# Softplus of lambda behind the second quad's evictions, layer 1's conditioning slices one tile later, and the last output columns turned ahead, in a two-layer hybrid trunk

**Profile.** The page is one execution under the profiler, slowest core; times in us unless marked ns, Lnnn a source line. Parts: engine busy times, 40 slices in busy tenths (PEclk is TensorE's granted clock), DMA queues, the critical chain, the costliest instruction groups (busy, mean ns, idle before and its releaser), DMA issues.

```text
span 1350.7 us, 23566 instructions
## 1 busy us (share of the span) xinstructions
PE 1316.6 (97%) x9683; PEld 1251.8 (93%) x9683; DVE 711.9 (53%) x1259; ACT 475.8 (35%) x631; POOL 47.6 (4%) x94
## 2 busy tenths in 40 slices
PE   5989999999999999999999999999999999999998
PEld 3778888899999999999999788999999999999997
DVE  4472673675544543554487158468554454254545
ACT  5423552363222221232354157236322232133231
POOL 3000000000000000000010000000000000000001
PEclk7999999999999999999999999999999999999999
DMA  9645566522222212222243545312222222222212
GB/s 296 210 147 171 199 205 213 172 79 79 78 94 93 92 64 94 79 77 93 66 140 109 186 171 190 125 63 94 79 79 94 93 81 75 94 68 88 93 33 95
DMA packets 115837, 157.10 MB, mean 116 GB/s; under 512 B 3543, under 2 KB 108984, under 8 KB 110645
## 3 DMA queue, kind: packets, MB, share of 16 engines
q1 hardware_dynamic: 108413, 112.55, 25.5%
q0 software_dynamic: 7168, 43.47, 9.4%
q10 hardware_dynamic: 184, 0.06, 0.0%
HBM read 153.08 MB, written 2.99 MB: 116 GB/s over the span
## 4 chain that ended last, share of the span: by engine, by line
PE 90%; DVE 4%; DMA 3%; ACT 1%; issue 1%; SPq 0%; POOLq 0%; DVEq 0%; ACTq 0%
PE ps L377 25%; PE ps L379 24%; PE ps L378 24%; PE ps L396 4%; PE ps L397 4%; PE ps L398 4%; PE ps L443 3%; DMA ada_w<-in_w_ada 2%; PE ps L608 1%; DMA ada_first<-in_w_ada 1%; DVE w_lo L986 1%; PE ps L454 1%; PE ps L563 1%; DVE norm_lo L996 0%; DVE work L1054 0%
## 5 line engine op out<-in xcount | busy, mean ns | idle before, releaser
L377 PE MATMUL ps<-norm_hi,w_hi 128*128 128x288 f32 x1792 | 534.1, 298 | 3.5 <-ACT work L839 3.5
L378 PE MATMUL ps<-norm_lo,w_hi 128*128 128x288 f32 x1792 | 529.5, 295 | 0.0
L379 PE MATMUL ps<-norm_hi,w_lo 128*128 128x288 f32 x1792 | 527.7, 294 | 0.0
L377 PEld LDWEIGHTS ps<-norm_hi,w_hi 128*128 128x128 f32 x1792 | 336.7, 188 | 22.1 <-issue 21.2
L379 PEld LDWEIGHTS ps<-norm_hi,w_lo 128*128 128x128 f32 x1792 | 338.4, 189 | 0.0
L378 PEld LDWEIGHTS ps<-norm_lo,w_hi 128*128 128x128 f32 x1792 | 337.4, 188 | 0.0
L986 DVE TENSOR_TENSOR w_lo<-w_raw,w_hi 128x2048 fp32r<-128x2048 f32 x91 | 208.4, 2290 | 85.4 <-ACT w_hi L695 85.2
L695 ACT ACTIVATE w_hi<-w_raw 128x2048 fp32r<-128x2048 f32 x91 | 173.8, 1910 | 141.5 <-PE ps L379 137.2
L377 PE MATMUL ps<-mid_hi,w_hi 128*128 128x288 f32 x704 | 209.2, 297 | 0.0
L378 PE MATMUL ps<-mid_lo,w_hi 128*128 128x288 f32 x704 | 207.7, 295 | 0.0
L379 PE MATMUL ps<-mid_hi,w_lo 128*128 128x288 f32 x704 | 207.0, 294 | 0.0
(11 more groups left out here) (212 smaller groups left out, 1377.8 us busy)
## 6 DMA issues: line engine op xcount, KB each, us to landing
w_raw<-in_ffn_w_up SPq DMA_DIRECT2D x44, 1024.0 KB, 5.0
ada_w<-in_w_ada POOLq DMA_DIRECT2D x40, 1024.0 KB, 5.2
w_raw<-in_w_in SPq DMA_DIRECT2D x20, 1024.0 KB, 5.1
w_raw<-in_ffn_w_down SPq DMA_DIRECT2D x16, 1024.0 KB, 5.1
ada_first<-in_w_ada SPq DMA_DIRECT2D x8, 1024.0 KB, 11.6
w_raw<-in_w_out SPq DMA_DIRECT2D x8, 1024.0 KB, 5.4
w_raw<-in_ffn_w_down SPq DMA_DIRECT2D x8, 768.0 KB, 4.7
work<-in_x_prompt SPq DMA_DIRECT2D x4, 512.0 KB, 6.1
```

The costliest lines, as they stand in the source:

```text
L377: T.matmul(out, WH[:, r, k, c:c + P], xh[:, k, h, :], start=start, stop=False)
L378: T.matmul(out, WH[:, r, k, c:c + P], xl[:, k, h, :], start=False, stop=False)
L379: last = T.matmul(out, WL[:, r, k, c:c + P], xh[:, k, h, :], start=False, stop=stop)
```

**Starting point.**

- median of 3 runs: 1350.42 us
- the profiled execution's own time: 1352.37 us
- its span: 1350.7 us
- TensorE matmul busy: 1316.6 us, 97%
- TensorE weight load busy: 1251.8 us, 93%
- VectorE busy: 711.9 us, 53%
- ScalarE busy: 475.8 us, 35%
- GpSimd busy: 47.6 us, 4%
- DMA over the span: 157.10 MB, mean 116 GB/s
- chain that ended last, by engine: PE 90%, DVE 4%, DMA 3%, ACT 1%, issue 1%

**Task.**

```python
mod = silu(c) @ w_ada + b_ada                      # conditioning, 6 * 1024 columns
sh1, sc1, g1, sh2, sc2, g2 = split(mod, 6)
hn = rmsnorm(x, norm1_g) * (1 + sc1) + sh1
xl, gl, bs, cs, hs = split(hn @ w_in, 5)           # five parts of 512 columns
xc = causal_conv(xl, st_lc, lru_conv_w) + lru_conv_b
r, ig = sigmoid(block_diag(xc, lru_wa, lru_ba)), sigmoid(block_diag(xc, lru_wx, lru_bx))
log_a = -8.0 * r * softplus(-lru_lambda)           # the softplus of lambda
h_seq = scan(a=exp(log_a), b=sqrt(-expm1(2 * log_a)) * ig * xc)
mix = concat(h_seq * gelu(gl), bs * causal_conv(cs * hs, st_sc, sc_conv_w)) @ w_out
x = x + g1 * mix
u, v = split((rmsnorm(x, norm2_g) * (1 + sc2) + sh2) @ ffn_w_up, 2)
x = x + g2 * ((gelu(causal_conv(u, st_fc, ffn_conv_w)) * v) @ ffn_w_down)
...
y = rmsnorm(x, final_g)                            # after the last layer
```

**Modification.** Five things are moved; no arithmetic is added or taken away, but for the order. On ScalarE, layer 0's copies of layer 1's vectors and the first part of the softplus (absolute value, exponential) come behind the evictions of tiles 4 to 7 and the split of pair 4; on VectorE the rest of the softplus comes behind the splits of pairs 4 and 5. In layer 1 the conditioning slices run after tiles 4, 5, 7, 8, ..., 20 in place of 4, 5, 6, ..., 19, and the two turns, copies and modulations of layer 1 come later to match. The loads of layer 1's small vectors on GpSimd's queue are issued once the last of the first conditioning blocks has landed. At the end, 14 of the 16 turns for output rows 3 and 4 come ahead of the last statistics, which use another PSUM bank; row 4 uses banks 4 and 5.

```diff
-        def stat_bank(h):
-            return PS[:, B_R + h, 400:406]
+        def stat_bank(m, h):
+            return PS[:, 2 if m == 2 * L + 1 and h else B_R + h, 400:406]
...
-        Y_BANK = [6, 4, 6, 0, 2, 6]
+        Y_BANK = [6, 4, 6, 0, 4, 6]
... (gpsimd)
-            for l in range(1, L):
-                vectors(pool, l, slice(None), v_in[l])
             nc.gpsimd.memset(BLK[:], 0.0).then_inc(pool_step, 1)
...
             pool.wait_ge(pool_step, 2)
             pool.wait_ge(first_full[3], 32)
+            for l in range(1, L):
+                vectors(pool, l, slice(None), v_in[l])
... (tensor)
+            def y_part(j, ks):
+
+                i, h, t0, w = token_tiles()[Y_ORDER[j]]
+                for k in ks:
+                    last = T.transpose(PS[0:w, Y_BANK[j] + k // 4, (k % 4) * P:(k % 4 + 1) * P], X[:, k, h, t0:t0 + w], IDN[:])
+                return last
...
+                late = 0 if l < L - 1 else 1
...
                 def slice_after(t):
 
-                    i, k = (t - 4) // 8, (t - 4) % 8
+                    if late and t == 6:
+                        return
+                    n = t - 4 - (late if t > 6 else 0)
+                    i, k = n // 8, n % 8
...
-                    if t in (12, 20):
-                        if t == 12:
-                            pe.wait_ge(gate_read, l * 8 + 4)
-                        ada_turn(l * 3 + (2 if t == 12 else 3))
+                    if t == 12 + 2 * late:
+                        pe.wait_ge(gate_read, l * 8 + 4 + 2 * late)
+                        ada_turn(l * 3 + 2)
+                    if t == 20 + late:
+                        ada_turn(l * 3 + 3)
                     slice_after(t)
...
-                            if c == 2:
+                            if c == 2 + late:
                                 pe.wait_ge(mod_ready, l * 3 + 2)
...
+            pe.wait_ge(psum_free[0], read(L - 1, T_DN[2] + KX - 2))
+            pe.wait_ge(x_ready, L * 24 - 1)
+            y_part(3, range(KX - 1))
+            pe.wait_ge(y_rows, 2)
+            y_part(4, range(KX - 1))
+            norm_stats(L * 2 + 1, 1)
+            for j in (3, 4):
+                y_part(j, [KX - 1]).then_inc(y_cols, 1)
             pe.wait_ge(y_rows, 3)
-            norm_stats(L * 2 + 1, 1)
-            for j in (3, 4, 5):
-                y_tile(j)
+            y_tile(5)
... (scalar)
                 split(l, 3)
+                act.wait_ge(ns_stored, l + 1)
+                for c in range(KH):
+                    act.wait_ge(tile_done, done(l, T_CS + c))
+                    A(pp(Z[c]), pr(slot(c % 2)), ACT.Copy)
+                    A(sp4(Z[c]), sm(slot(c % 2)), ACT.Copy).then_inc(psum_free[c % 2], 1)
+                    if c == 1:
+                        split(l, 4)
                 if l == 0:
                     act.wait_ge(v_cols, 3)
                     A(VEC[:, 1, 0:366], PS[:, B_R, 0:366], ACT.Copy).then_inc(v_ready, 1)
...
                     A(SMALL[:, 88:96], SMALL[:, 80:88], ACT.Exp, scale=-1.0).then_inc(lam_e, 1)
-                act.wait_ge(ns_stored, l + 1)
-                for c in range(KH):
... (the same loop, taken out here)
                 split(l, 5)
...
                 split(l, 6)
-                ada_rows(l * 3 + 2)
+                if l < L - 1:
+                    ada_rows(l * 3 + 2)
                 gates(1)
                 root(1)
                 split(l, 7)
+                if l == L - 1:
+                    ada_rows(l * 3 + 2)
...
-                ada_rows(l * 3 + 3)
+                if l < L - 1:
+                    ada_rows(l * 3 + 3)
                 split(l, 11)
+                if l == L - 1:
+                    ada_rows(l * 3 + 3)
... (vector)
                 split(l, 3)
-                if l == 0:
-                    softplus()
                 dve.wait_ge(ns_stored, l + 1)
...
                 split(l, 4)
                 split(l, 5)
+                if l == 0:
+                    softplus()
...
-                modulation(l * 3 + 2, 16, CUR[:, 16:32])
+                if l < L - 1:
+                    modulation(l * 3 + 2, 16, CUR[:, 16:32])
...
                 sc_product(2)
+                if l == L - 1:
+                    modulation(l * 3 + 2, 16, CUR[:, 16:32])
...
-                    if m == 0:
+                    if m == (0 if l < L - 1 else 2):
                         modulation(l * 3 + 3, 32, CUR[:, 32:48])
...
-                    else:
+                    if m:
                         sum_square(l * 2, m - 1)
```

More of the change, by code:

```diff
@@ L478, in norm_stats @@
                 for t0, w, c in half_tiles(h):
-                    last = T.matmul(stat_bank(h)[0:w, c:c + 1], acc_of(h)[:, t0:t0 + w], AVG[:, 0:1],
+                    last = T.matmul(stat_bank(m, h)[0:w, c:c + 1], acc_of(h)[:, t0:t0 + w], AVG[:, 0:1],
                                     start=True, stop=True)
@@ L557, in _ @@
             last.then_inc(tile_done, 1)
+            def y_part(j, ks):
[3 more added lines that the diff above has]
+                return last
             def y_tile(j):
[L561 to L564, removed]
+                y_part(j, range(KX)).then_inc(y_cols, 1)
             for l in range(L):
                 rounds = len(ada_rounds(l))
+                late = 0 if l < L - 1 else 1
                 def slice_after(t):
-                    i, k = (t - 4) // 8, (t - 4) % 8
+                    if late and t == 6:
+                        return
+                    n = t - 4 - (late if t > 6 else 0)
+                    i, k = n // 8, n % 8
                     if t == 4:
@@ L719, in std @@
                 act.wait_ge(stat_done, m * 2 + (h - 1))
-                A(STD[:, 3 * h:3 * h + 2], stat_bank(h)[:, 3 * h:3 * h + 2], ACT.Sqrt, bias=EPST[:])
-                A(STD[0:HS, 3 * h + 2:3 * h + 3], stat_bank(h)[0:HS, 3 * h + 2:3 * h + 3], ACT.Sqrt,
+                A(STD[:, 3 * h:3 * h + 2], stat_bank(m, h)[:, 3 * h:3 * h + 2], ACT.Sqrt, bias=EPST[:])
+                A(STD[0:HS, 3 * h + 2:3 * h + 3], stat_bank(m, h)[0:HS, 3 * h + 2:3 * h + 3], ACT.Sqrt,
                   bias=EPST[0:HS, :]).then_inc(std_ready, 1)
```

**Predicted.** TensorE, busy for 97% of the span, was taken to bound the kernel. Layer 0's 2.7, layer 1's 3.7, the head's 1.0 and the tail's 0.9 sum to 8.3 us less: 1342.1 us, 8 in 10 between 1338.5 and 1346.5 us.

**Outcome.** New time over old: 0.9937, so faster.

| | before | after |
|---|---|---|
| median | 1350.42 us (5 runs, 1349.38 to 1353.31) | 1343.17 us (5 runs, 1341.33 to 1344.25) |
| ratio to the kernel before | | 0.9937, 95% interval 0.9924 to 0.9951 |
| span of the profiled execution | 1350.7 us | 1341.5 us |
| its own time | 1352.37 us | 1343.17 us |

The medians differ by 7.25 us, the ratio says 8.5 us (6.6 to 10.3 us). The two profiled spans differ by 9.2 us, more than the medians, because the profiled execution of the kernel before (1352.37 us of its own) was one of its longer ones.

What follows compares the result with a forecast made beforehand.

Steps and rivals of the forecast that it cites:

- The standstill of layer 0 and the clock behind it: Layer 0, tile 6: TensorE's 3.5 us wait for an eviction and 1.7 us of lowered clock both go, 5.2 us.
- The new wait that should give 2.5 us of it back: Layer 0, tile 6: pair 6's earlier load delays the conditioning slice; some 1.5 us wait, about 1 us clock; net 2.7 us.
- Layer 1's skipped slice: Layer 1, tile 6: no slice there, so the 2.7 us wait and 1 us of low clock go, net 3.7 us.
- The head: Start of the kernel: sixteen small loads (0.37 MB) leave the first conditioning block's 14.34 us landing, about 1 us less.
- The tail: End of the kernel: with 14 of 24 turns made ahead, the last row product starts some 0.9 us earlier.
- The strongest way to a slower kernel: Layer 1's later turn waits for the third gate's reading; TensorE stands most of 6.4 us, ending near 1354 us.

**Why the prediction was right in sum, and which of its terms were wrong.**

The forecast was 1342.1 us, 8.3 us less; 1343.17 us was measured, 7.25 us less by the medians and 8.5 us by the ratio. The main cause is the one expected: the kernel is bound by TensorE, and most of the gain is the standstill at tile 6 of layer 0, where TensorE waited 3.5 us for an eviction behind lambda's work. With lambda's work moved alone the kernel took 5.0 us less (3.2 to 6.6), with layer 1's conditioning slices moved alone 2.6 us less (1.3 to 3.9). But two terms of the sum were mis-sized in opposite directions and one gave nothing: by the traces layer 0 gave 4.3 us where 2.7 was forecast, layer 1 2.9 for 3.7, the head -0.7 for 1.0, the tail 1.0 for 0.9. That the total came so near is in part luck.

- **The standstill of layer 0 and the clock behind it (5.2 us): right.** In the trace of the whole change tile 4's slice is 16.06 us ahead of tile 6's, in place of 21.26. That the slow tile 6 (granted clock 0.79) is the standstill's own cost was tested by filling the wait with unused matmuls: in the trace the clock stayed at 1.00 and the stretch fell by 1.5 us (13.68 to 12.17), though the next slice's load then came 1.86 us late and the kernel's time did not change (1351.12 beside 1351.67 us). The Trainium skill, "TensorE: Matmul & The Clock Gate", section "What's actually happening", says that an idle array is given half its clock, 1.2 GHz; the trace agrees on the level, with a granted clock of 0.50 behind the 2.7 us wait of layer 1 before the change.
- **The new wait that should give 2.5 us of it back (1.5 us of waiting, 1 us of clock): mis-sized.** I reasoned that pair 6's load would fall on the conditioning slice's load, as in layer 1. It does (377 GB/s in that stretch of the changed kernel), but the slice landed 5.7, 6.1, 6.1 and 7.8 us after issue in the four traces with lambda's work moved, with some 6.7 us free: three times no wait, and once 1.1 us, with no clock drop. So layer 0 gave 4.3 us in the mean of the traces and not 2.7. Part of the 5.2 us was still lost, to small waits at later slices (1.6 us in layer 0 after the change, 0.7 us before).
- **Layer 1's skipped slice (3.7 us): mis-sized.** Its 2.7 us wait for a load and the low clock behind it went, as said. But that wait, read from one execution, was the longest of four: 2.68, 2.08, 1.87 and 0.87 us in traces that still had it. The mean gain in layer 1's stretch is 2.9 us, and with the slices moved alone the kernel took 2.6 us less.
- **The head (1 us less): failed.** By moving the small loads of layer 1's vectors I took 0.37 MB at 345 GB/s off the load that the chain showed, the first conditioning block. That block did land over 1 us sooner (12.8 to 13.1 us after issue, 13.9 to 14.7 with the loads at their old place), but the work on the first tokens was ready only 0.1 us ahead of it in the kernel before, and the tokens did not come sooner (4.9 to 5.9 us after issue, 4.1 to 5.2 with the loads at their old place). With the loads moved alone the time was 1.0001 of before; with them put back into the changed kernel it was 1343.28 us beside 1343.17. What failed is the step from "the longest load on the chain" to "the end comes sooner by what it loses": work beside it was as long, and the trace of the kernel before showed that already.
- **The tail (0.9 us): about right in size, in part by another mechanism.** Turning most of the last columns ahead of the statistics shortened the stretch from the last matmul to the end from 10.03 to 12.10 us (six traces) to 9.5 us (two). The smallest difference, 0.5 us, is the turns' place; what comes on top, up to 2.1 us, goes with the clock: the old tail let TensorE stand for 2.0 us before the statistics, and the turns behind it then ran at a clock of 0.52 or 0.66 in two of the six traces. I had not counted that: the 4.16 us for 24 turns that I started from came from one of those two, and at clock 1.00 they took 2.84 us.

The strongest way to a slower kernel, a late turn in layer 1 waiting for the third gate, did not occur: in none of the four kernels with the later turn does TensorE wait at it, and layer 1 takes 606.8 to 607.0 us in all four.

What stays open is whether and why the first tokens land later when sixteen small loads of another queue leave. The Trainium skill, "DMA: Bandwidth & Descriptors", section "Queues, rings and completion order", says that each DMA engine takes turns between the queues that have work. By that the tokens should have come sooner; the traces show 4.9 to 5.9 us in place of 4.1 to 5.2, so no such gain, and the measurement decides. The same rule does fit the 1 MB loads of conditioning slices: 5.0 us after issue with little beside them, 5.7 to 8.8 us beside loads of weights.

**What to carry to other kernels.**

Where TensorE bounds a kernel, a standstill of it costs its own length and, if the clock falls, the slow stretch behind it (here 3.5 us and some 1.5 us); read both from the windows, and look at the load that the next stage will then ask for earlier, since that is where the gain can be given back. A wait for a DMA read from one execution is one draw: other traces of the same stretch showed 0.9 to 2.7 us, so size such a term by several. Bytes taken off one load on the chain help only as far as the chain beside it is shorter.

**What the runs showed of the hardware.**

The granted clock did not fall from 1.00 (2.4 GHz) towards 0.50 (1.2 GHz) after every standstill of TensorE. It fell after the 3.5 us at tile 6 of layer 0 (0.79 in the window of 87 to 95 us in the kernel before, 0.70 where only the loads of layer 1's vectors were moved), and after the 2.7 and 2.1 us at tile 6 of layer 1 (0.50 in the window of 747 to 749 us in the kernel before, 0.61 in that of 744.8 to 746.8 us where only lambda's work was moved). It stayed at 1.00 after waits of 1.1 and 0.9 us. In between it went either way: after two waits of 1.9 us it fell once (0.50 from 749.4 to 751.4 us where only the vectors' loads were moved) and stayed once (1.00 where unused matmuls filled the standstill), and with the 2.0 us of the old tail it fell in two traces (0.66 and 0.52) and stayed in four (1.00). The 1 MB load of one conditioning slice landed 5.0 us after issue with little beside it, and 6.7 to 8.8 us after issue in layer 1's crowded stretch, over the eight traces.
